# Experts placed by descending unit count, second stream read from the end, and an expert loop over single blocks with one row buffer and one output buffer

**Profile.** The page is one execution under the profiler, slowest core; times in us unless marked ns, Lnnn a source line. Parts: engine busy times, 40 slices in busy tenths (PEclk is TensorE's granted clock), DMA queues, the critical chain, the costliest instruction groups (busy, mean ns, idle before and its releaser), DMA issues. The chain is left out here.

```text
span 3437.6 us, 54815 instructions
## 1 busy us (share of the span) xinstructions
PE 2963.8 (86%) x17860; PEld 1505.5 (44%) x17860; DVE 1378.4 (40%) x2706; ACT 975.9 (28%) x2216; POOL 443.5 (13%) x781
## 2 busy tenths in 40 slices
PE   5799999996889999999997899639999999889960
PEld 1244444444566666666665454323333333333320
DVE  2222332223667777788875455450000000000019
ACT  0122222223556656666663011001111111001114
POOL 0000000001333322222221010000000000000015
PEclk8899999998989999999998999759999999999985
DMA  9410011005988987776665553124443848999838
GB/s 343 161 37 37 37 43 48 37 31 180 343 314 305 307 293 266 249 257 222 233 203 168 177 181 122 54 107 157 172 157 109 304 154 312 398 377 338 303 138 336
DMA packets 278852, 688.24 MB, mean 200 GB/s; under 512 B 29056, under 2 KB 30336, under 8 KB 278520
## 3 DMA queue, kind: packets, MB, share of 16 engines
q1 hardware_dynamic: 208592, 456.18, 38.4%
q0 software_dynamic: 64528, 218.54, 17.9%
q10 hardware_dynamic: 5528, 11.02, 0.9%
HBM read 605.26 MB, written 80.37 MB: 199 GB/s over the span
## 5 line engine op out<-in xcount | busy, mean ns | idle before, releaser
L420 PE MATMUL z<-w_in_sb,hT 128*128 128x512 f32 (+1 forms) x1360 | 601.0, 602 | 0.7 <-ACT hT L455 0.7
L420 PEld LDWEIGHTS z<-w_in_sb,hT 128*128 128x128 f32 (+1 forms) x1360 | 255.1, 190 | 322.6 <-issue 320.2
L833 POOL DMA_DIRECT2D v_ring<-cache_v x512 | 276.8, 541 | 770.0 <-issue 765.7
L1855 PE MATMUL e_gu<-wg,xT 128*64 128x512 f32 x1344 | 304.8, 607 | 22.3 <-DMA wg<-w_exp_gate 21.6
L1855 PE MATMUL e_gu<-wu,xT 128*64 128x512 f32 x1344 | 300.8, 601 | 18.0 <-DMA wu<-w_exp_up 18.0
L910 PE MATMUL ps_turned<-ident,k_ring 128*128 128x128 f32 x2048 | 304.9, 288 | 12.7 <-DVE kTs L1107 12.7
L1883 PE MATMUL e_y<-wd,ehT 128*64 128x512 f32 x1344 | 300.7, 600 | 14.1 <-DMA wd<-w_exp_down 12.6
L910 PEld LDWEIGHTS ps_turned<-ident,k_ring 128*128 128x128 f32 x2048 | 230.5, 145 | 166.8 <-issue 141.5
L1008 ACT ACTIVATE kTs<-ps_turned 128x512 f32<-128x512 f32 x384 | 224.7, 598 | 243.2 <-PE ps_turned L910 239.8
L1926 DVE TENSOR_TENSOR hh<-e_gu,sg 128x512 f32<-128x512 f32 x42 | 29.0, 691 | 622.0 <-PE e_gu L1855 622.0
L1034 ACT ACTIVATE p_probs<-p_scores,neg_chunk_max 128x512 f32<-128x512 f32 (+3 forms) x320 | 196.5, 624 | 46.9 <-DVE neg_chunk_max L1151 46.8
(11 more groups left out here) (302 smaller groups left out, 3348.8 us busy)
## 6 DMA issues: line engine op xcount, KB each, us to landing
v_ring<-cache_v POOLq DMA_DIRECT2D x512, 256.0 KB, 4.5
k_ring<-cache_k SPq DMA_DIRECT2D x512, 256.0 KB, 4.3
wg<-w_exp_gate SPq DMA_DIRECT2D x33, 2048.0 KB, 10.6
wu<-w_exp_up SPq DMA_DIRECT2D x33, 2048.0 KB, 11.6
wd<-w_exp_down SPq DMA_DIRECT2D x33, 2048.0 KB, 10.0
scratch_y<-y SPq DMA_DIRECT2D x42, 512.0 KB, 10.2
kT<-w_ada SPq DMA_DIRECT2D x6, 2048.0 KB, 16.4
V<-w_ada SPq DMA_DIRECT2D x6, 2048.0 KB, 16.6
```

The costliest lines, as they stand in the source:

```text
L420: last = pe.matmul(z[0:R, c, :], hT[:, k, 0:R], w[:, k, c * 512:(c + 1) * 512], start=(k == 0), stop=(k == KD - 1))
L833: eng.dma_start(ring[:, u, j, :], cache[0, ds(page, 1)].rearrange(layout)).then_inc(arrived[u], 16)
L1855: last = pe.matmul(ps_gu[rows, n, :], xT[:, k, rows], w[:, s, k, :], start=(k == 0), stop=(k == KD - 1), skip_group_check=True)
```

**Timings so far.**

- median of 3 executions: 3438.44 us (3436.94 to 3441.41)
- the profiled execution's own time: 3439.2 us
- its span in the trace: 3437.6 us
- PE busy in the span: 2963.8 us (86%)
- DVE, ACT, POOL busy: 1378.4, 975.9, 443.5 us
- weight loads of the expert stage: 33 each of `wg`, `wu`, `wd`, 2048 KB a load
- blocks (stores of `y`): 42

**Reference program.**

```
h2 = modulate(x, p['g_norm2'], mod[3], mod[4])
expert = g_idx * EXPERTS_PER_GROUP + e_idx            # top-1 of 4 groups, top-2 of its 8 experts
yb = (silu(xblk @ w_eg[e]) * (xblk @ w_eu[e])) @ w_ed[e]
out = out.at[row_token].add(yb * row_weight)
```

**Change tried.**

`routing` ranks the experts by their unit count, largest first (the lower number first among equals), in place of the expert number. Stream 1 takes its units from the end downward: block b holds unit b and unit (total - 1 - b). The expert of each unit is found on 100 partitions (one for each stream and block) in place of one, and turned to a row by a PE transpose. `fresh` is "not equal" in place of "greater". The matrix `first` (broadcast on load) goes, a 100 x 2 table `uid` comes.

`experts` loops over single blocks, so their number can be odd. `xg` and `y` have one buffer: a gather waits for the transposes of the block before, the copy to `y` for the store of the block before. SP's order in a step changes. One more transfer of zeros (10 in place of 9, 1024 KB) is issued in `project`, since `SURE_BLOCKS` falls from 34 to 32.

```diff
-SURE_BLOCKS = -(-2 * NTOK // P // 2) * 2
+SURE_BLOCKS = 2 * NTOK // P // 2 * 2
...
-                c.link(v.tensor_tensor(cmp_f[:], first[:], nb[:].unsqueeze(1).to_broadcast([P, NE, NE]), ALU.mult))
+                c.link(v.tensor_scalar(key[:], nb[:], float(NE), None, ALU.mult))
+                c.link(v.tensor_tensor(key[:], key[:], iota[:, 0:NE], ALU.subtract))
+                c.link(v.tensor_tensor(cmp_f[:], key[:].unsqueeze(1).to_broadcast([P, NE, NE]),
+                                       key[:].unsqueeze(2).to_broadcast([P, NE, NE]), ALU.is_gt))
+                c.link(v.tensor_tensor(cmp_f[:], cmp_f[:], nb[:].unsqueeze(1).to_broadcast([P, NE, NE]), ALU.mult))
...
+                c.link(v.tensor_tensor(turn[:, k, :], turn[:, k, :], late[:, k, :], ALU.mult))
+                c.link(v.tensor_tensor(blk[:, k, :], unit[:, k, :], turn[:, k, :], ALU.add))
...
+            blocks = eng.value_load(r["blocks"][0:1, 0:1], min_val=0, max_val=NB)
             for b in range(LEAD):
-                step(b, b % 2, b // 2)
-            with eng.Fori(LEAD // 2, NPAIR + 1) as i:
-                with eng.If(i < pairs):
-                    for u in range(2):
-                        step(2 * i + u, u, i)
-                with eng.If(i == pairs):
-                    finish(i)
+                step(b)
+            with eng.Fori(LEAD, NB + 1) as b:
+                with eng.If(b < blocks):
+                    step(b)
+                with eng.If(b == blocks):
+                    finish(b)
...
-                    if not isinstance(b, int) or b >= 3:
-                        store_y(b - 3, 1 - u)
                     if not isinstance(b, int) or b >= 1:
                         load_d(b - 1)
+                    if not isinstance(b, int) or b >= 2:
+                        store_y(b - 2)
...
-                    waited(pool, xT_done, b - 1)
+                    waited(pool, xT_done, b)
...
-                    waited(act, y_out[u], 16 * i)
+                    waited(act, y_out, 16 * b)
```

More of the change, by code:

```diff
@@ L1501, in routing @@
         iota = sb("iota", [P, P])
-        first = sb("first", [P, NE, NE])
+        uid = sb("uid", [2 * NB, 2])
         tok = sb("tok", [P, T])
@@ L1558, in _ @@
             def _(sp):
-                for dst, src in ((before, io["c_before"]), (iota, io["c_iota"]), (tok, io["c_tok"]),
-                                 (first, io["c_first"].broadcast_to([P, NE * NE]).rearrange("p (a b) -> p a b", a=NE))):
+                for dst, src in ((before, io["c_before"]), (iota, io["c_iota"]), (tok, io["c_tok"]), (uid, io["c_uid"])):
                     sp.dma_start(dst[:], src).then_inc(params_in, 16)
@@ L1653, in _ @@
+                mine = uid[:, 0:1]
+                c.link(v.tensor_tensor(uid[:, 1:2], uid[:, 1:2], total[0:2 * NB, :], ALU.mult))
+                c.step(v.tensor_tensor(mine, mine, uid[:, 1:2], ALU.add))
                 c.link(v.tensor_tensor(end[:], start[:], nb[:], ALU.add))
-                c.link(v.tensor_tensor(cmp_h[:], iota[:, 0:2 * NB:2], end[:, NE - 1:NE].to_broadcast([P, NB]), ALU.is_lt))
+                c.step(v.tensor_tensor(cmp_e[:], mine.to_broadcast([2 * NB, NE]), start[0:2 * NB, :], ALU.is_ge))
@@ L1656, in _ @@
+                c.step(v.tensor_tensor(cmp_l[:], mine.to_broadcast([2 * NB, NE]), end[0:2 * NB, :], ALU.is_lt))
                 c.link(v.tensor_reduce(half[:], cmp_h[:], AX.X, ALU.add))
[L1658 to L1667, removed]
+                c.step(v.tensor_copy(r["blocks"][:], half[0:1, :]))
@@ L1670, in _ @@
                 c.step(v.memset(fresh[:, :, 0:1], 1.0))
[L1671 removed]
+                dve.wait_ge(be_turned, 1)
+                c.link(v.tensor_copy(be[:].rearrange("p s b -> p (s b)"), ps_tok[0:1, 128:128 + 2 * NB]))
+                c.link(v.tensor_tensor(fresh[:, :, 1:NB], be[:, :, 1:NB], be[:, :, 0:NB - 1], ALU.not_equal))
                 for s in range(2):
@@ L1691, in _ @@
                     c.link(v.tensor_tensor(row[:, k, :], row[:, k, :], dest[k][:], ALU.add))
-                    c.step(v.scalar_tensor_tensor(out=dest[k][:], in0=unit[:, k, :], scalar=float(UNIT), in1=dest[k][:],
+                    c.step(v.scalar_tensor_tensor(out=turn[:, k, :], in0=unit[:, k, :], scalar=-2.0,
+                                                  in1=last_unit[:].to_broadcast([P, T]), op0=ALU.mult, op1=ALU.add))
+                    c.link(v.scalar_tensor_tensor(out=row[:, k, :], in0=late[:, k, :], scalar=float(UNIT), in1=row[:, k, :],
                                                   op0=ALU.mult, op1=ALU.add))
-                    c.step(v.scalar_tensor_tensor(out=row[:, k, :], in0=late[:, k, :], scalar=float(UNIT), in1=row[:, k, :],
+                    c.link(v.tensor_tensor(turn[:, k, :], turn[:, k, :], late[:, k, :], ALU.mult))
+                    c.link(v.tensor_tensor(blk[:, k, :], unit[:, k, :], turn[:, k, :], ALU.add))
+                    c.link(v.scalar_tensor_tensor(out=dest[k][:], in0=blk[:, k, :], scalar=float(P), in1=row[:, k, :],
                                                   op0=ALU.mult, op1=ALU.add))
[L1697 to L1700, removed]
                     c.step(v.tensor_copy(r["dest"][:, k, :], dest[k][:]))
@@ L1806, in load_d, with store_y, step, finish @@
                     load(b, wd, io["w_exp_down"], wd_in)
-                def store_y(b, u):
+                def store_y(b):
                     sp.wait_ge(y_kept, b + 1)
                     sp.sem_inc(held_sp, 1)
-                    sp.dma_start(dram["y"][ds(b * P, P), :], y[:, u, :]).then_inc(y_out[u], 16)
-                def step(b, u, i):
+                    sp.dma_start(dram["y"][ds(b * P, P), :], y[:]).then_inc(y_out, 16)
+                def step(b):
                     load_g(b)
                     load_u(b)
-                    if not isinstance(b, int) or b >= 3:
-                        store_y(b - 3, 1 - u)
                     if not isinstance(b, int) or b >= 1:
                         load_d(b - 1)
[L1821 to L1827, removed]
+                    if not isinstance(b, int) or b >= 2:
+                        store_y(b - 2)
+                def finish(blocks):
+                    load_d(blocks - 1)
+                    store_y(blocks - 2)
+                    store_y(blocks - 1)
+                    sp.wait_ge(y_out, 16 * blocks)
+                    sp.sem_inc(held_sp, 1)
                 each_block(sp, step, finish)
@@ L1872, in turn_h, with down @@
                     last.then_inc(hT_done, 1)
-                def down(b, u, i):
+                def down(b):
                     pe.wait_ge(hT_kept, b + 1)
@@ L1885, in down, with step @@
                     last.then_inc(y_done, 1)
-                def step(b, u, i):
-                    gate_up(b, u, i)
-                    turn_x(b + 1, 1 - u, i + u)
+                def step(b):
+                    gate_up(b)
+                    turn_x(b + 1)
                     if not (isinstance(b, int) and b == 0):
-                        down(b - 1, 1 - u, i + u - 1)
+                        down(b - 1)
                     turn_h(b)
-                turn_x(0, 0, 0)
-                each_block(pe, step, lambda pairs: down(2 * pairs - 1, 1, pairs - 1))
+                turn_x(0)
+                each_block(pe, step, lambda blocks: down(blocks - 1))
             @block.scalar
@@ L1915, in step @@
                     if not (isinstance(b, int) and b == 0):
-                        keep_y(b - 1, 1 - u, i + u - 1)
+                        keep_y(b - 1)
                 keep_x(0)
-                each_block(act, step, lambda pairs: keep_y(2 * pairs - 1, 1, pairs - 1))
+                each_block(act, step, lambda blocks: keep_y(blocks - 1))
             @block.vector
             def _(dve):
-                def step(b, u, i):
+                def step(b):
                     waited(dve, hT_done, b)
@@ L1928, in step @@
                     nc.vector.tensor_copy(hT[:], ps_h[:]).then_inc(hT_kept, 1)
-                each_block(dve, step, lambda pairs: None)
+                each_block(dve, step, lambda blocks: None)
 def combine(nc, io, out, dram, mem, r):
@@ L2228, in program @@
             "row_token": sb("row_token", [P, NB + 2]),
-            "pairs": sb("pairs_in_use", [1, 1], I32),
+            "blocks": sb("blocks_in_use", [1, 1], I32),
         }
```

63 lines of the change are left out of this document (37 added, 26 removed).

**Effect.** The kernel now needs 1.6% less time.

| | before | after |
|---|---|---|
| median of the runs of this comparison | 3437.69 us (3436.61 to 3441.41, 4 runs) | 3382.03 us (3376.92 to 3389.69, 4 runs) |
| ratio, 95% interval | | 0.9841 [0.9827, 0.9856] |
| span of the profile | 3437.6 us | 3375.3 us |
| start of the program to the start of routing | 2211.3 us | 2205.7 us |
| routing, then to the first gate | 81.0 + 20.6 us | 74.0 + 20.3 us |

The change is faster by 55.7 us in the medians, where 58 were predicted. The spans differ by 62.3 us. So they lie within what that start varies by and can't be put down to the edit, and the profile after is one of the shorter executions. What remains, 56.7, agrees with the medians.

A forecast was written before the change was run, and what follows sets the result against it. PE was taken to bound the expert stage, losing time only where weights come late. The terms sum to -58.2 us, taking the profiled 3439.2 to 3381.0, or 3380 as median, with a range of 3364 to 3408.

The forecast's parts named there:

- one block less: Expert stage: the single-block loop does 41 blocks where pairs made 42, saving 22.5 us.
- three stretches: Blocks 15 to 17, 24 to 28 and 29 to 33 of before lose 57.2 us to late weights; this goes.
- pair at block 12: Both streams load a new expert in block 12, with single loads in neighbouring blocks: +11 us, bounds 7 to 15.
- start: Stream 1 now loads in block 1, so weights come late in the first blocks: +6 us, bounds 3 and 10.
- end: The last block needs a new `wd`, issued only after block 39's down: +10 us, bounds 8 and 13.
- routing and loads: Routing's cheaper operations save 3 us; a small table replacing the load of `first` saves 1.5 us.
- first rows: Before gate 0 one gather fewer shares the DMA bandwidth: -1 us, 1.7 at most.
- the loop: Branches at every block instead of every second stay hidden: 0 us, upper bound 1 us for each of some 20 extra.
- the store behind the `wd` loads gives a little back: At block 12's pair, the store now standing behind the `wd` loads slightly lowers the loss; no separate size given.
- The run of three-load blocks: Rival: transfers in blocks 1 to 13 outlast PE, +29 us (3409) or +42 (3422); chance 0.13.
- One row buffer, one output buffer: Single `xg` and `y` buffers cost 0: 20.3 us remain for a gather, 22.5 until the next copy to `y`.
- The rival on the other side: PE waits for a gather in each block, 41 us per us beyond 20.3; 3532 us at a 24 us landing; chance 0.03.

The follow-up runs named there:

- the three kernels that put pairs back: Changed kernel with the old placement in whole, 3412.47 us; only stream 1 forward from the middle, 3419.41 us; only experts by number, 3404.11 us.
- both of the last two edits: Changed kernel with the loop ended at the blocks in use and the last block's down weights loaded early into the gate buffers: 3363.15 us.
- both halves undone: Changed kernel with the placement of before: experts by number, stream 1 forward from its middle; single-block loop kept: 3412.47 us.
- number order kept: Changed kernel with experts by number instead of by unit count, stream 1 still read from the end: 3404.11 us.

**Why the prediction was right, point by point.**

| term | predicted | measured |
|---|---|---|
| one block less | -22.5 | -22.5 (41 stores, 22.51 us a block) |
| three stretches | -57.2 | -57.2 (the 35 blocks outside the three places lose nothing) |
| pair at block 12 | +11 | +10.4 (77.9 - 67.5) |
| start | +6 | +5.2 (47.9 against 42.7) |
| end | +10 | +11.5 (42.7 against 31.2) |
| routing and loads | -4.5 | -7.0 (74.0 against 81.0) |
| first rows | -1 | -0.3 (20.3 against 20.6) |
| the loop | 0 | +4.0 (exit 11.7 against 7.7) |
| sum | -58.2 | -55.9 |

That the sum came this close is partly luck. The loop, the end and the first rows cost 6.2 us more than predicted, and routing, the start and the pair 3.9 less.

Of before, the 42.7 us at the start run from the first gate (2312.9) to 2355.6; the 31.2 at the end run from 3290.8 to the end of the last down, 3314.89 + 7.09.

**The three stretches and the pair.** The step that read them as pairs of loads is shown by the three kernels that put pairs back. By the table the placement wins 57.2 and gives back 10.4, 5.2 and 11.5, which leaves 30.1; undoing it cost 32.2, with the 1.9 named there in it. That the store behind the `wd` loads gives a little back, as the prediction has it, isn't shown: with the old placement the new order on SP gained nothing. Block 12 lost 7.4 us of idle PE and 2.9 of slower matmuls (70.46 busy in place of 67.5, granted clock 0.96). The 10.4 are one profile's: in four experiments that leave the placement and the gathers alone the same pair cost 8.9, 9.0, 10.1 and 10.4.

**The run of three-load blocks.** This rival fell. All three loads of a block are there nine times in a row, and land 9.9 to 11.3 us after issue, about half a us later than in the earlier trace rows. DMA issues of blocks 2 to 10 (KB each, median us from issue to landing):

```profile
wd<-w_exp_down SPq DMA_DIRECT2D x9, 2048.0 KB, 10.4
wg<-w_exp_gate SPq DMA_DIRECT2D x9, 2048.0 KB, 9.9
wu<-w_exp_up SPq DMA_DIRECT2D x9, 2048.0 KB, 11.3
```

The DMA engines moved 327 GB/s there, and PE waited for nothing. Little was left: with doubled gathers they moved 348 GB/s at a DMA share of 0.99, and the nine blocks lost 0.9 us. The Trainium skill, page "DMA: Bandwidth & Descriptors", section "Anatomy of one DMA", gives its fixed part of each transfer for those that POOL issues; the loads and stores here are issued by SP, so the prediction carried it over. Paid one after another, it would have made each of these blocks an estimated 23.6 us; they took 22.51, so here it lies at least in part under the transfer ahead.

**The start.** Its size was right, its parts less so. Timeline of after (start, length, what PE waited for):

```profile
2300.05 9.85 PE L1865 MATMUL e_gu<-wg,xT 128*64 128x512 f32 x32 [8.42 <-DMA wg<-w_exp_gate]
...
2321.66 8.79 PE L1865 MATMUL e_gu<-wg,xT 128*64 128x512 f32 x32 [2.46 <-DMA wg<-w_exp_gate]
...
2330.24 7.07 PE L1865 MATMUL e_gu<-wu,xT 128*64 128x512 f32 x32
...
2340.34 7.09 PE L1893 MATMUL e_y<-wd,ehT 128*64 128x512 f32 x32 [2.01 <-DMA wd<-w_exp_down]
```

Gate 1 waited 2.46 us and then ran 1.7 us longer (8.79 against 7.09). After that delay `wu`, for which I had 1 to 3 us, was there in time, and the down waited 2.01. The late weight was one step earlier than I said. That is one profile's: with an even number of blocks and with both of the last two edits, which leave the start as it is, gate 1 waited 1.08 us and not at all for its weight, and it was `wu` that came late, by 2.60 and 3.02 us, as predicted. The first two blocks take 48.3 us in either. With no load in block 1 (both halves undone; number order kept) they take 42.9 and 43.0, which shows that this load is the cost.

**The end.** The mechanism is as predicted, with 1.5 us more than its value and inside its bounds. The same view of the last two downs and of SP:

```profile
3228.64 7.09 PE L1893 MATMUL e_y<-wd,ehT 128*64 128x512 f32 x32
...
3238.44 0.38 SPq L1800 DMA_DIRECT2D wd<-w_exp_down  x1
...
3247.50 8.87 PE L1893 MATMUL e_y<-wd,ehT 128*64 128x512 f32 x32 [11.19 <-DMA wd<-w_exp_down]
```

The down of block 39 ends 2.7 us ahead of the issue (3235.73 to 3238.44; I had 2.6). The load is in use 9.06 us later, where I had taken the shortest landing, 7.7. Slower matmuls add 1.78 (I had 1.8).

**Routing.** It gained 2.5 us more than I took. The trip from DVE to PE and back was far below the 1.2 us that I chose (1.0 of it), the table replaced `first` with the larger part of its range (0.5), and I had rounded down by 0.5. Another 0.6 is DVE's wait for the counts from PE (3.57 us before, 2.99 after), which the edit doesn't touch. DVE's rows after, for the earlier trace rows:

```profile
2208.97 0.17 DVE L1610 MEMSET ones<- 128x128 f32 x1 [3.56 <-DMA uid<-c_uid]
...
2242.45 0.25 DVE L1682 COPY rt_be<-rt_ps_tok 1x100 f32<-1x100 f32 x1 [0.19 <-PE rt_ps_tok L1583]
```

DVE's first wait fell from 5.57 to 3.56 us. The copy behind the transpose waits only 0.19, since other small operations cover the trip.

**The loop by single blocks: the step that was mis-sized.** I costed the branches between the blocks, at nothing, and these did cost nothing. I did not count the iterations past the last block. Nine in place of four are 5 x 0.79 = 4.0 us, on the path, since the next stage waits behind them. They lay within the upper bound of that step, but by luck: it was set for branches between blocks that PE might feel, not for iterations past the end.

**One row buffer, one output buffer: 0.** PE waited for no gather after the first; the longest landing of `xg` was 8.6 us, and 11.0 with doubled gathers, where 20.3 were free. The rival on the other side therefore has no support. That the copies to `y` and their stores cost nothing follows from the 35 blocks without a gap; it wasn't tried by itself.

**What to carry to other kernels.**

Where weights are loaded on demand by several streams, count the loads that fall in each step, not their total: 33 loads cost between nothing and 12 us apiece, by whether two fall in one block or one in the last. A placement is judged by both streams together, since here each half of it alone was worth 0 to 12 us and the two together 32 us. Look at the last step too: a new weight there has nothing in front of it, and a loop with a fixed upper bound pays for each iteration that it doesn't use.

**What the runs showed that was not expected.**

- An iteration that does nothing but compare and branch takes 0.79 us, and nine of them sat on the path.
- A lone pair of loads costs 7.0 to 7.5 us if at most one of its two neighbouring blocks loads, and 8.9 to 11.7 between two blocks that load.
- After waits of 8.42, 2.46 and 11.19 us, 32 matmuls took 9.85, 8.79 and 8.87 us in place of 7.09, in stretches whose granted clock was 0.91 and 0.88, so partly at the lower level of 1.2 GHz. So a wait of 2.46 us cost 4.2 there. The length of the wait doesn't decide this alone: with both of the last two edits, the `wu` matmuls of block 0 waited 2.54 us and still took 7.09. What else decides is open.

```profile
2314.28 7.09 PE L1871 MATMUL e_gu<-wu,xT 128*64 128x512 f32 x32 [2.54 <-DMA wu<-w_exp_up]
```
